# Weight tiles prepared in two operations of 512 columns, and TensorE waiting for the half it begins to use

## The chip, the cores and the metric

One core of one Trainium2 chip runs the whole program. The metric is the device time of one execution in microseconds. The kernel before takes 2354.76 us (median of 3 runs, 2353.51 to 2355.36).

## The reference, cut to what matters

Two transformer blocks on 256 tokens of width 1024, in fp32. The weights are read once each and everything else stays on the chip.

```python
# first block
proj = h @ w_in[l]                    # q, k, v, r, a_lr, su, sv, g_a, g_b
o = gla_chunked(q, k, v, log_a)       # gated linear attention, chunks of 64
merged = sigmoid(g_a) * o_gla + sigmoid(g_b) * o_sgu
x = x + gate1 * (merged @ w_out[l])
q = h2 @ peer_w_q[l]                  # 8 heads, two key sets, top 16 of 128 x 128
y2 = sum over chosen experts of  softmax(score) * gelu(h2 . peer_down[e]) * peer_up[e]
# second block, two layers, on 256 latent and 256 context tokens
p = h @ w_in_2[l]                     # three attention mixers
x = x + gt_a * rms(merge(attention) @ w_out_2[l])
x = x + gt_f * rms((silu(h @ w_gate) * (h @ w_up)) @ w_down)   # hidden width 2816
```

The modulation vectors (shift, scale, gate) are `silu(c) @ w_ada`, six widths of 1024 for each layer.

## The kernel before, in words

**Precision.** Each large product is computed from fp32 numbers that are split in two parts: `hi`, the number rounded to TensorE's faster fp32r format, and `lo`, the remainder. The product is the sum of three matmuls, hi*hi, hi*lo and lo*hi (`pairs`). So each weight tile must be split before TensorE can use it: ScalarE copies it into `hi` (`split_hi`, L819), and VectorE subtracts `hi` from the tile to get `lo` (`split_lo`, L1194).

**Weight tiles.** All weights come in 758 tiles of 128 partitions x 1024 columns (512 KB; eight tiles of the latent key projection have 640), in one list `ORDER`. 614 of them are split for TensorE; the other 144 are modulation weights, which VectorE multiplies itself (`times_c`). SyncE (SP) starts their transfers in order into `RAW`, a ring of 4 buffers: the transfer of tile n waits until tile n - 4 has both halves done (`hi` and `lo`, L669). The split tile goes to `SPL`, a ring of 3 buffers: `split_hi` waits for the landing of the tile and until TensorE has used split tile k - 3 (`used`). `split_lo` waits for `hi`.

**Order.** Every engine walks through the same list of steps, `PLAN`, in its own program. Ahead of the steps that use a tile, ScalarE and VectorE prepare tiles up to two split tiles further (`LEAD = 2`, `prepare`), and then do their own part of the step (copies out of PSUM, activations, masks, norms). Both engines work strictly in this order, so work behind a preparation waits for it, and the other way round.

**TensorE** uses a split tile in three ways. `tok` (L1826; tokens in rows: projections, output products) takes a tile of four blocks of 256 columns: for each of two token halves, for each of four blocks k, three matmuls of 256 columns, 24 in all. `feat` (L1841; features in rows: expert down-projections, feed-forward input, queries) takes eight blocks of 128 columns, three matmuls of 256 token columns for each, 24 in all; the early expert tiles are taken in four steps of two blocks (`ks`). `second_product` (L1998; expert up-projections, feed-forward output) has for each of two token halves i, for each half h of the 1024 columns, three matmuls of 512 columns, 12 in all; it also waits for the split hidden activations in `WHL` (`hh` from ScalarE, `hl` from VectorE). Before a tile's first matmul TensorE waits for `hi` and `lo` of the tile. Semaphores count per engine and stage, so `hi` of a tile is a count of ScalarE's "ring" semaphore and `lo` one of VectorE's; a wait whose count has been passed already is left out (`Engine.wait_ge`).

**Stages**, in us of the profiled execution: modulation and the mixers of the first block to 300; queries, top-16 search and the first product of 90 expert tiles, whose results are written to HBM (`kept`), to 537; the gate matrices, one-hot products of VectorE and TensorE with more expert tiles between them, to 694; the second product of the kept expert tiles, with their activations read back by ScalarE's queue, to about 945; the other 38 expert tiles (both products) with the context's first projections, to 1210; then attention, output products and feed-forward of the two layers to the end.

Of the kernel before, what the change touches and what calls it, by code (L numbers as in the profile page):

```python
# [7 lines left out]
ALU = mybir.AluOpType  # L8
ACT = mybir.ActivationFunctionType
AX = mybir.AxisListType  # L10
F32 = mybir.dt.float32
# [352 lines left out]
def program(nc, dram, out_d, xs_d, as_d, vec_d, T):  # L364
    with ExitStack() as st:
# [5 lines left out]
        def v2(ap, a):  # L371
            return ap.rearrange("p (a b) -> p a b", a=a)
# [26 lines left out]
        def width(n):  # L399
            return ORDER[n][-1][1] - ORDER[n][-1][0]  # L400

        def raw(n):
            return RAW[:, (n % NRAW) * 1024:(n % NRAW) * 1024 + width(n)]

        def split(n):
            z = (SPLIT_NO[n] % NSPL) * 2048
            return SPL[:, z:z + width(n)], SPL[:, z + 1024:z + 1024 + width(n)]

        def pairs(a, b):
            return ((a[0], b[0]), (a[0], b[1]), (a[1], b[0]))  # L410
# [32 lines left out]
        for l in range(2):  # L443
            for s in range(2):
                m = MOD[:, 48 + 96 * l + 48 * s:96 + 96 * l + 48 * s]
                n = 16 * (2 + 4 * l + 2 * s)
# [178 lines left out]
        for l, s in ((0, 0), (0, 1), (1, 0), (1, 1)):  # L625
            m, q = mods[(l, s)], QS[(l, s)]
# [22 lines left out]
        def hid(key):  # L649
            w = (hidden[key] % 3) * 512  # L650
            return WHL[:, w:w + 256], WHL[:, w + 256:w + 512]
# [157 lines left out]
        def scalar_program(e):  # L809
            act = Engine(e, "act", T)  # L810

            def A(out, in_, func, *points, bias=0.0, scale=1.0, accum=None):
                if accum is None:
                    ins = e.activation(out, in_, func, bias=bias, scale=scale)  # L814
                else:
                    ins = e.activation(out, in_, func, bias=bias, scale=scale, accum_out=accum)  # L816
                ins.then_inc(*act.up(*points))

            def split_hi(n):  # L819
                act.stage = "ring"  # L820
                act.wait_ge(T.at("raw", n))
                k = SPLIT_NO[n]
                if k >= NSPL:
                    act.wait_ge(T.at("used", SPLITS[k - NSPL]))
                A(split(n)[0], raw(n), ACT.Copy, ("hi", n))

            def squares(x3, ss, junk, *points):
                for i in range(2):
# [330 lines left out]
            def prepare(chunks, done):  # L1159
                upto = min(max([done] + [lead(n) for n in chunks]), len(ORDER))  # L1160
                for n in range(done, upto):
                    if IS_SPLIT[n]:
                        split_hi(n)
                return upto
# [8 lines left out]
        def vector_program(e):  # L1173
            dve = Engine(e, "dve", T)

            def tt(out, a, b, op, *points):
                e.tensor_tensor(out, a, b, op).then_inc(*dve.up(*points))  # L1177
# [16 lines left out]
            def split_lo(n):  # L1194
                hi, lo = split(n)
                dve.stage = "ring"
                dve.wait_ge(T.at("hi", n))
                tt(lo, raw(n), hi.bitcast(F32), ALU.subtract, ("lo", n))

            doubles = []  # L1200

# [578 lines left out]
            def prepare(chunks, done):  # L1780
                upto = min(max([done] + [lead(n) for n in chunks]), len(ORDER))
                for n in range(done, upto):
                    if IS_SPLIT[n]:
                        split_lo(n)
                    else:
                        times_c(n)
                return upto
# [13 lines left out]
        def tensor_program(e):  # L1801
            pe = Engine(e, "pe", T)
# [12 lines left out]
            def mm(out, lhsT, rhs, start, stop, *points):  # L1815
                ins = e.matmul(out, lhsT, rhs, start=start, stop=stop, skip_group_check=True)  # L1816
                if points:
                    ins.then_inc(*pe.up(*points))
# [7 lines left out]
            def tok(key, b, Hs, n):  # L1826
                chunks = CHUNKS[key]
                for c, m in enumerate(chunks):
                    hi, lo = split(m)
                    pe.wait_ge(T.at("hi", m), T.at("lo", m))  # L1830
                    w = (v2(hi, 4), v2(lo, 4))
                    for i in range(2):
                        for k in range(4):
                            hs = [h[:, 4 * c + k, i * P:(i + 1) * P] for h in Hs]
                            for q, (x, y) in enumerate(pairs(hs, [v[:, k, :] for v in w])):
                                last = i == 1 and k == 3 and q == 2
                                done = [("used", m)] + [("full", key)] * (c == 1)
                                mm(b[:, i * n:(i + 1) * n], x, y, c == 0 and i == 0 and k == 0 and q == 0,
                                   c == 1 and k == 3 and q == 2, *(done if last else ()))

            def feat(m, out, Hs, *points, ks=range(8)):  # L1841
                hi, lo = split(m)
                pe.wait_ge(T.at("hi", m), T.at("lo", m))
                w = (v2(hi, 8), v2(lo, 8))
                for k in ks:
                    for q, (x, y) in enumerate(pairs([v[:, k, :] for v in w], [h[:, k, :] for h in Hs])):
                        last = k == 7 and q == 2
                        mm(out, x, y, k == 0 and q == 0, last, *((("used", m),) + points if last else ()))
# [39 lines left out]
            def qk(j):  # L1888
                b = take(("qk", j), MIX)
                for n, m in enumerate(CHUNKS[("qk", j)]):  # L1890
                    feat(m, b[:, n * 256:(n + 1) * 256], H[0], *((("full", ("qk", j)),) if n == 1 else ()))
# [10 lines left out]
            def project(kind):  # L1902
                def run(j):
                    key = (kind, j)
                    tok(key, take(key, MIX), H[0], 256)
                return run
# [55 lines left out]
            def wout(j):  # L1962
                pe.wait_ge(T.at("out", ("mT", 1, 1)))
                tok(("wout", j), take(("wout", j), MIX), H[0], 256)

            def wq(h):
                b = take(("wq", h), MIX)
                pe.wait_ge(T.at("hT", "h2", 1))
                for n, m in enumerate(CHUNKS[("wq", h)]):
                    feat(m, b[:, n * 256:(n + 1) * 256], H[0], *((("full", ("wq", h)),) if n == 1 else ()))  # L1970
# [26 lines left out]

            def second_product(key, m, banks, first, last, *points):  # L1998
                hi, lo = split(m)
                pe.wait_ge(T.at("hh", key), T.at("hl", key), T.at("hi", m), T.at("lo", m))  # L2000
                for i in range(2):
                    for h in range(2):
                        xs = [x[:, i * P:(i + 1) * P] for x in hid(key)]
                        ys = [y[:, h * 512:(h + 1) * 512] for y in (hi, lo)]
                        for q, (x, y) in enumerate(pairs(xs, ys)):
                            end = i == 1 and h == 1 and q == 2
                            mm(banks[2 * i + h], x, y, first and q == 0, last and q == 2,
                               *((("used", m), ("second", key)) + points if end else ()))

            def pe_(j, q):  # L2010
                b = take(("pe", j), EARLY) if q == 0 else ps("pe", j)
                feat(CHUNKS[("pe", j, 0)][0], b[:, 0:256], H[0], ("full", ("pe", j)), ks=range(2 * q, 2 * q + 2))
# [5 lines left out]
            def pu(j):  # L2018
                if j == SEQ[0]:
                    for c in range(4):  # L2020
                        take(("py", c), (c,))
                second_product(("peer", j), CHUNKS[("pu", j)][0], [ps("py", c) for c in range(4)], j == SEQ[0], j == P - 1,
                               *((("full", ("py",)),) if j == P - 1 else ()))
# [11 lines left out]
            def pj(l, s, j):  # L2035
                key = ("pj", l, s, j)
                b = take(key, PROJ[(l, s)])
                pe.wait_ge(T.at("hT", (l, s, "a"), 1))
                tok(key, b, H[s], 160 if j == 7 else 256)
# [89 lines left out]
            def fy(l, s, j):  # L2129
                if j == 0:  # L2130
                    for c in range(4):
                        take(("fy", l, s, c), (c,))
                second_product((l, s, j), CHUNKS[("fy", l, s, j)][0], [ps("fy", l, s, c) for c in range(4)], j == 0,
                               j == NF - 1, *((("full", ("fy", l, s)),) if j == NF - 1 else ()))
# [109 lines left out]
```

## Time and profile before

| | |
|---|---|
| median of 3 runs | 2354.76 us (2353.51 to 2355.36) |
| profiled execution, its device time | 2354.8 us |
| its span in the trace | 2353.1 us |
| TensorE busy / weight loads busy | 2133.9 (91%) / 1912.5 us (81%) |
| VectorE busy | 1701.2 us (72%) |
| ScalarE busy | 1132.4 us (48%) |
| split into `hi` on ScalarE, 614 operations | 644.6 us |
| split into `lo` on VectorE, 614 operations | 742.4 us |
| DMA, mean | 188 GB/s |

The span is from the first to the last instruction of the program. Busy times of engines overlap. A matmul's duration in the trace contains its way through the array, so matmuls follow each other faster than their durations say (256 columns have a mean of 286 ns and follow at less than half of that), and a busy TensorE is not TensorE at its peak. "Idle before" is the time an engine stood still ahead of an instruction, with the instruction or transfer that ended the wait. In the rows L814 is ScalarE's plain activation helper, L1177 VectorE's two-operand helper, L1816 TensorE's matmul helper, L672 the transfer of a weight tile.

### The profile page before, as it was taken

How to read it: one execution, taken by the hardware profiler on the slowest of the kernel's cores; microseconds unless marked ns; L12 is line 12 of the kernel's file. 1: busy time of each engine (PE TensorE's matmuls, PEld its weight loads, DVE VectorE, ACT ScalarE, POOL GpSimd, SP SyncE). 2: the span in 40 equal slices, each digit the busy share in tenths (PEclk: the TensorE clock that was granted, in tenths of full speed). 3: DMA queues.
4: the chain of work that ended last, by engine and by line, in shares of the span. 5: the costliest groups of instructions: out<-in, count | busy, mean ns of one | idle time of the engine just before them, and what ended most of it. 6: DMA issues, size and time to landing. Idle time of an engine off the chain costs nothing.

```text
span 2353.1 us, 37589 instructions
## 1 busy us (share of the span) xinstructions
PE 2133.9 (91%) x14571; PEld 1912.5 (81%) x14571; DVE 1701.2 (72%) x3238; ACT 1132.4 (48%) x1928; POOL 65.9 (3%) x83
## 2 busy tenths in 40 slices
PE   2998889999999999988987898899999998898998
PEld 2987789999997777877875576799989987667997
DVE  5667669889998777778875667578876676755555
ACT  2643444555555444544444555544444455454444
POOL 1000000000000000000001010000000000000000
PEclk9999989999999999999997998999999999998999
DMA  8648646664458788677851120467868764204664
GB/s 284 196 145 268 210 152 195 214 226 141 146 167 260 260 261 264 230 264 238 257 200 54 59 92 27 155 225 234 272 223 253 259 212 131 72 1 155 188 188 132
DMA packets 140015, 441.94 MB, mean 188 GB/s; under 512 B 15672, under 2 KB 38496, under 8 KB 139328
## 3 DMA queue, kind: packets, MB, share of 16 engines
q1 hardware_dynamic: 109440, 396.93, 52.3%
q10 hardware_dynamic: 25776, 23.97, 3.0%
q0 software_dynamic: 4624, 18.64, 2.3%
q8 instruction: 117, 1.92, 0.3%
q14 instruction: 58, 0.48, 0.1%
HBM read 425.72 MB, written 13.76 MB: 187 GB/s over the span
## 4 chain that ended last, share of the span: by engine, by line
PE 46%; DVE 16%; issue 11%; DMA 9%; ACT 5%; POOL 0%; ACTq 0%; DVEq 0%; POOLq 0%; SPq 0%
PE bk L1816 44%; DVE SPL L1177 4%; DMA TMP<-kept 4%; DMA RAW<-in_peer 3%; PE bk L1822 2%; DVE R L1177 2%; ACT SPL L814 2%; ACT R L816 2%; DVE RAW L1211 1%; DVE R L1186 1%; ACT R L814 1%; DVE TMP L1177 1%; DVE ST L1677 1%; DMA kept<-TMP 1%; DVE EXT L1211 1%
## 5 line engine op out<-in xcount | busy, mean ns | idle before, releaser
L1177 DVE TENSOR_TENSOR SPL<-RAW,SPL 128x1024 fp32r<-128x1024 f32 (+1 forms) x614 | 742.4, 1217 | 333.5 <-ACT SPL L814 332.1
L814 ACT ACTIVATE SPL<-RAW 128x1024 fp32r<-128x1024 f32 (+1 forms) x614 | 644.6, 1054 | 623.6 <-PE bk L1816 279.2
L1816 PE MATMUL bk<-HH,SPL 128*128 128x256 f32 x3840 | 737.4, 286 | 22.4 <-DVE SPL L1177 15.7
L1816 PEld LDWEIGHTS bk<-HH,SPL 128*128 128x128 f32 x3840 | 611.1, 191 | 30.6 <-issue 13.5
L1816 PE MATMUL bk<-SPL,WHL 128*128 128x512 f32 x2328 | 554.1, 392 | 16.4 <-DVE WHL L1177 11.0
L1816 PE MATMUL bk<-HL,SPL 128*128 128x256 f32 x1920 | 541.1, 282 | 0.0
L1816 PEld LDWEIGHTS bk<-SPL,WHL 128*128 128x128 f32 x2328 | 428.2, 188 | 110.8 <-issue 20.4
L1816 PEld LDWEIGHTS bk<-HL,SPL 128*128 128x128 f32 x1920 | 365.4, 190 | 2.5
L1816 PE MATMUL bk<-SPL,HH 128*128 128x256 f32 (+1 forms) x1664 | 300.7, 285 | 30.3 <-DVE SPL L1177 24.4
L1816 PEld LDWEIGHTS bk<-SPL,HH 128*128 128x128 f32 x1664 | 259.0, 193 | 39.7 <-issue 24.3
L814 ACT ACTIVATE R<-bk 128x256 f32<-128x256 f32 (+4 forms) x350 | 167.5, 499 | 211.4 <-PE bk L1816 177.1
L1816 PE MATMUL bk<-R 128*64 128x256 f32 (+8 forms) x944 | 216.2, 403 | 25.2 <-ACT R L814 15.9
L1816 PE MATMUL bk<-SPL,HL 128*128 128x256 f32 (+1 forms) x832 | 234.9, 282 | 0.0
L1816 PEld LDWEIGHTS bk<-R 128*64 128x64 f32 (+5 forms) x944 | 122.3, 175 | 89.9 <-issue 28.4
L1211 DVE CUSTOM_DVE_ANT_0 RAW<-RAW,TMP 128x1024 f32<-128x1024 f32 x144 | 174.7, 1220 | 14.9 <-DMA RAW<-in_ada 7.4
L1816 PEld LDWEIGHTS bk<-SPL,HL 128*128 128x128 f32 x832 | 160.7, 193 | 0.0
L1822 PE MATMUL bk<-cons,R 128*128 128x128 f32 (+1 forms) x626 | 101.3, 301 | 53.1 <-DVE R L1186 17.3
L1822 PEld LDWEIGHTS bk<-cons,R 128*128 128x128 f32 (+1 forms) x626 | 77.4, 152 | 84.7 <-issue 24.1
L1816 PE MATMUL bk<-HCH,SPL 128*128 128x256 f32 x704 | 130.5, 284 | 3.9 <-DVE SPL L1177 2.5
L816 ACT ACTIVATE R<-bk,ST 128x512 f32<-128x512 f32 (+1 forms) x120 | 73.2, 614 | 101.7 <-DVE ST L1677 101.6
L1816 PEld LDWEIGHTS bk<-HCH,SPL 128*128 128x128 f32 x704 | 111.4, 193 | 5.8 <-issue 3.6
L1816 PE MATMUL bk<-SPL,HCH 128*128 128x256 f32 (+1 forms) x512 | 97.5, 293 | 8.6 <-DVE HCL L1177 7.0
(139 smaller groups left out, 1889.6 us busy)
## 6 DMA issues: line engine op xcount, KB each, us to landing
RAW<-in_peer SPq DMA_DIRECT2D x256, 512.0 KB, 4.7
RAW<-in_ada SPq DMA_DIRECT2D x144, 512.0 KB, 4.8
RAW<-in_ffn SPq DMA_DIRECT2D x132, 512.0 KB, 4.2
RAW<-in_win SPq DMA_DIRECT2D x96, 512.0 KB, 4.8
RAW<-in_ffd SPq DMA_DIRECT2D x66, 512.0 KB, 4.4
RAW<-in_wout SPq DMA_DIRECT2D x32, 512.0 KB, 4.7
kept<-TMP ACTq DMA_DIRECT2D x88, 128.0 KB, 2.3
TMP<-kept ACTq DMA_DIRECT2D x66, 128.0 KB, 5.4
```

Of the source, the lines that this page charges most:

```text
L814: ins = e.activation(out, in_, func, bias=bias, scale=scale)
L816: ins = e.activation(out, in_, func, bias=bias, scale=scale, accum_out=accum)
L1177: e.tensor_tensor(out, a, b, op).then_inc(*dve.up(*points))
L1186: e.scalar_tensor_tensor(out=out, in0=a, scalar=s, in1=b, op0=op0, op1=op1).then_inc(*dve.up(*points))
L1211: e.tensor_tensor_reduce(out=raw(n) if last else spare[n in in_ext], in0=raw(n), in1=c, scale=1.0, scalar=0.0, op0=ALU.mult, op1=ALU.add, ...
L1677: e.tensor_reduce(stat(128 + n % 4, 1, s), ps(*key)[:, 0:256 if s else 512], AX.X, ALU.max, negate=True).then_inc(*dve.up(("max", l, s, n)))
L1816: ins = e.matmul(out, lhsT, rhs, start=start, stop=stop, skip_group_check=True)
L1822: ins = e.transpose(b[0:rows, n * P:(n + 1) * P], a, ident)
```

## The change

ScalarE copies a tile into `hi` in two operations, first the left half of the columns (signal `hi0`), then the right (signal `hi`, as before). VectorE subtracts in two operations, each after its half of `hi`, with the signals `lo0` and `lo`. TensorE waits for `hi0` and `lo0` ahead of the blocks that lie in the left half (k < 2 in `tok`, k < 4 in `feat`, h = 0 in `second_product`) and for `hi` and `lo` ahead of the others. In `tok` and `second_product` the second token half finds both waits passed. SyncE's wait and the release of `SPL` stay as they are.

```diff
--- before.py
+++ after.py
@@ -822,7 +822,9 @@
                 k = SPLIT_NO[n]
                 if k >= NSPL:
                     act.wait_ge(T.at("used", SPLITS[k - NSPL]))
-                A(split(n)[0], raw(n), ACT.Copy, ("hi", n))
+                w = width(n) // 2
+                A(split(n)[0][:, 0:w], raw(n)[:, 0:w], ACT.Copy, ("hi0", n))
+                A(split(n)[0][:, w:2 * w], raw(n)[:, w:2 * w], ACT.Copy, ("hi", n))
 
             def squares(x3, ss, junk, *points):
                 for i in range(2):
@@ -1194,8 +1196,11 @@
             def split_lo(n):
                 hi, lo = split(n)
                 dve.stage = "ring"
-                dve.wait_ge(T.at("hi", n))
-                tt(lo, raw(n), hi.bitcast(F32), ALU.subtract, ("lo", n))
+                w = width(n) // 2
+                for half in range(2):
+                    c = slice(half * w, (half + 1) * w)
+                    dve.wait_ge(T.at("hi" if half else "hi0", n))
+                    tt(lo[:, c], raw(n)[:, c], hi[:, c].bitcast(F32), ALU.subtract, ("lo" if half else "lo0", n))
 
             doubles = []
 
@@ -1827,10 +1832,10 @@
                 chunks = CHUNKS[key]
                 for c, m in enumerate(chunks):
                     hi, lo = split(m)
-                    pe.wait_ge(T.at("hi", m), T.at("lo", m))
                     w = (v2(hi, 4), v2(lo, 4))
                     for i in range(2):
                         for k in range(4):
+                            pe.wait_ge(*[T.at(n + "0" * (k < 2), m) for n in ("hi", "lo")])
                             hs = [h[:, 4 * c + k, i * P:(i + 1) * P] for h in Hs]
                             for q, (x, y) in enumerate(pairs(hs, [v[:, k, :] for v in w])):
                                 last = i == 1 and k == 3 and q == 2
@@ -1840,9 +1845,9 @@
 
             def feat(m, out, Hs, *points, ks=range(8)):
                 hi, lo = split(m)
-                pe.wait_ge(T.at("hi", m), T.at("lo", m))
                 w = (v2(hi, 8), v2(lo, 8))
                 for k in ks:
+                    pe.wait_ge(*[T.at(n + "0" * (k < 4), m) for n in ("hi", "lo")])
                     for q, (x, y) in enumerate(pairs([v[:, k, :] for v in w], [h[:, k, :] for h in Hs])):
                         last = k == 7 and q == 2
                         mm(out, x, y, k == 0 and q == 0, last, *((("used", m),) + points if last else ()))
@@ -1997,9 +2002,10 @@
 
             def second_product(key, m, banks, first, last, *points):
                 hi, lo = split(m)
-                pe.wait_ge(T.at("hh", key), T.at("hl", key), T.at("hi", m), T.at("lo", m))
+                pe.wait_ge(T.at("hh", key), T.at("hl", key))
                 for i in range(2):
                     for h in range(2):
+                        pe.wait_ge(*[T.at(n + "0" * (h == 0), m) for n in ("hi", "lo")])
                         xs = [x[:, i * P:(i + 1) * P] for x in hid(key)]
                         ys = [y[:, h * 512:(h + 1) * 512] for y in (hi, lo)]
                         for q, (x, y) in enumerate(pairs(xs, ys)):
```

## Rows read from the trace of the kernel before

**Rows 1.** Waits of TensorE, whole span: us in total, times, longest us

```profile
PE bk L1816 <- DVE SPL L1177: 45.1, 33, 5.3
...
PE bk L1816 <- DVE WHL L1177: 11.0, 15, 1.2
```

**Rows 2.** The same, stretches 60-178, 178-265, 1008-1210, 1490-1760 us, in this order

```profile
PE bk L1816 <- DVE SPL L1177: 4.3, 3, 2.8
...
PE bk L1816 <- DVE SPL L1177: 15.8, 11, 3.6
...
PE bk L1816 <- DVE SPL L1177: 8.6, 9, 3.2
...
PE bk L1816 <- DVE SPL L1177: 12.0, 6, 5.3
```

**Rows 3.** Busy times of stretches: us, busy us (instructions), TensorE clock, DMA share, GB/s

```profile
178.30:265.00 86.70, 67.66 (x528) 65.31 (x529) 65.62 (x98) 30.06 (x34) 0.00 (x0) 0.95 0.84 281
536.60:693.90 157.30, 155.68 (x1328) 155.24 (x1328) 155.07 (x545) 87.49 (x197) 0.00 (x0) 0.99 0.46 143
694.00:945.00 251.00, 240.72 (x1038) 193.08 (x1039) 194.26 (x323) 121.36 (x175) 0.58 (x1) 1.00 0.80 261
```

**Rows 4.** Groups by shape, VectorE then ScalarE: count, busy us, mean ns, idle before

```profile
L1177 DVE TENSOR_TENSOR SPL<-RAW,SPL 128x1024 fp32r<-128x1024 f32 x606 | 736.1, 1222 | 333.0 <-ACT SPL L814 331.6
...
L1177 DVE TENSOR_TENSOR WHL<-TMP,WHL 128x256 fp32r<-128x256 f32 x96 | 40.1, 418 | 8.5 <-ACT WHL L814 8.5
...
L1177 DVE TENSOR_TENSOR HL<-bk,HH 128x512 fp32r<-128x512 f32 x14 | 9.5, 690 | 7.6 <-ACT HH L814 7.5
...
L814 ACT ACTIVATE SPL<-RAW 128x1024 fp32r<-128x1024 f32 x606 | 638.8, 1058 | 619.5 <-PE bk L1816 275.1 <-DMA RAW<-in_peer 178.4 <-DMA RAW<-in_win 68.0
...
L814 ACT ACTIVATE WHL<-TMP 128x256 fp32r<-128x256 f32 x96 | 38.7, 403 | 1.9 <-DVE TMP L1177 1.8
...
L814 ACT ACTIVATE HH<-bk 128x512 fp32r<-128x512 f32 x14 | 8.2, 602 | 12.8 <-PE bk L1822 12.7
```

**Rows 5.** Timeline, two tiles in a row, VectorE and ScalarE: start, us, operation

```profile
1515.63 2.36 DVE L1177 TENSOR_TENSOR SPL<-RAW,SPL 128x1024 fp32r<-128x1024 f32 x2 [2.16 <-ACT SPL L814]
...
1741.67 1.98 ACT L814 ACTIVATE SPL<-RAW 128x1024 fp32r<-128x1024 f32 x2
```

**Rows 6.** Timeline, one turn of the ring of RAW buffers near 240 us

```profile
239.96 2.59 SPq L672 DMA_DIRECT2D RAW<-in_win  x2
...
244.43 1.06 ACT L814 ACTIVATE SPL<-RAW 128x1024 fp32r<-128x1024 f32 x1 [3.06 <-DMA RAW<-in_win]
...
245.53 1.23 DVE L1177 TENSOR_TENSOR SPL<-RAW,SPL 128x1024 fp32r<-128x1024 f32 x1 [0.29 <-ACT SPL L814]
...
246.83 0.33 SPq L672 DMA_DIRECT2D RAW<-in_win  x1
```

**Rows 7.** Chain of waits, expert stage: start, us, what

```profile
749.64 6.82 DMA TMP<-kept
...
761.00 1.14 DVE SPL L1177
...
762.81 1.14 DVE SPL L1177
...
764.31 7.04 DMA TMP<-kept
```

**Rows 8.** Timeline of TensorE at two stalls

```profile
1644.39 0.36 PE L1816 MATMUL bk<-HCH,SPL 128*128 128x256 f32 x1 [0.79 <-DVE SPL L1177]
...
1744.11 0.55 PE L1816 MATMUL bk<-HH,SPL 128*128 128x256 f32 x1 [5.26 <-DVE SPL L1177]
```

**Rows 9.** Chain of waits, inside one tile and over several

```profile
409.10 2.59 PE bk L1816 x22
...
409.10 22.50 PE bk L1816 x191
```

**Rows 10.** Page, part 4: chain that ended last, share by line

```profile
PE bk L1816 44%; DVE SPL L1177 4%; DMA TMP<-kept 4%; DMA RAW<-in_peer 3%; PE bk L1822 2%; DVE R L1177 2%; ACT SPL L814 2%; ACT R L816 2%; DVE RAW L1211 1%; DVE R L1186 1%; ACT R L814 1%; DVE TMP L1177 1%; DVE ST L1677 1%; DMA kept<-TMP 1%; 
```

## The prediction

> **What bounds the kernel now.** I read the waits of TensorE first, because its idle time is all that this change can give back. The reader is to see how small the sum is: before matmuls on the weight buffer TensorE sat idle 45.1 us, in 33 places, for the VectorE half of the preparation, and the longest was 5.3 us; 11.0 us more went to the split hidden activations (WHL) [rows 1]. Taken by stretch, the 45.1 us lie in four places: 4.3 us in 60 to 178 us, 15.8 in 178 to 265, 8.6 in 1008 to 1210, 12.0 in 1490 to 1760 [rows 2]. Elsewhere they hardly exist. The busy times by stretch come second [rows 3]: in 178 to 265 us TensorE works 67.66 of 86.70 us with the DMA engines at 0.84; in the gate stage (536.6 to 693.9) TensorE (155.68) and VectorE (155.07) both fill the 157.30 us; in 694 to 945 TensorE has 240.72 of 251.00. Third, the prices of the operations by shape [rows 4] and of two in a row [rows 5]; fourth, the ring of weight buffers [rows 6] and the chain of waits in the expert stage [rows 7].
>
> **Prices.** VectorE's subtraction of a weight tile takes 1222 ns for 1024 columns, the same subtraction into WHL 418 ns for 256, so 1.047 ns a column and 0.69 us for 512; the 128x512 subtraction into HL, with one operand in PSUM, took 690 [rows 4]. Two of 1024 in a row end 2.36 us after the start, so the second starts 2.36 - 1.22 = 1.14 us after the first [rows 5]; 1024 columns are 1.07 of it, and 0.07 us is what each operation costs an engine that never waits. ScalarE: 1058 ns and 403 ns give 0.853 ns a column and 0.62 us for 512 (the 128x512 copy out of PSUM took 602) [rows 4]; two in a row end after 1.98 us [rows 5], the second starts 0.94 us in, 0.87 are columns, again 0.07. Each of 614 tiles thus adds 0.07 us to a saturated VectorE or ScalarE, 43 us in all on each, most of it beside TensorE's work.
>
> What it buys, from the landing of a tile. Before: 1.06 + 1.22 = 2.28 us to the first matmul. After: first half 0.62 + 0.69 = 1.31, so **0.97 us earlier**, if both engines stand idle. The second half comes at about 0.62 + 0.62 + 0.69 = 1.93 us, because VectorE's second operation starts 0.62 after its first; so the whole tile, and with it the RAW buffer, is free 0.35 us earlier. The products on the first half last 0.7 us in the shortest case (six of 256 columns at 0.118 us [rows 9], or three of 512 at 240.72 / 1038 = 0.232 [rows 3]), which brings TensorE to 2.0: the second half is there just in time. Where VectorE comes late to the tile (its turn in program order, not ScalarE, holds it), only 1.22 - 0.69 = 0.53 us is gained and the buffer comes 0.07 later.
>
> The added wait in TensorE's stream stands between matmuls. 22 matmuls inside one tile took 2.59 us and 191, over at least seven boundaries with exactly such waits on both semaphores, 22.50: 0.118 us each both times [rows 9]. I take zero for a satisfied wait; below zero it can't be, since a wait that is met starts nothing sooner, and the upper bound is what the rounding of 0.118 could hide in a tile of 24, some 0.02 us each, 12 us over 614. Queued behind a waiting TensorE are only its own later matmuls, and behind them the release of the weight buffer (used). ScalarE's new operation waits for nothing. VectorE's second wait (hi) is met wherever VectorE is the late one. SP still waits for the second halves, and the order of DMAs stays.
>
> **The sum by stretch.**
>
> 60 to 178 us: three stalls, 4.3 us [rows 2]. They give 0.53 + 0.97 + 0.6 = 2.1; VectorE's own chain follows, so I carry half: **-1.0** (0 to -2.1).
>
> 178 to 265 us: this is a ring. The DMA leaves at 239.96, ScalarE starts at 244.43 on its landing, VectorE at 245.53, and at 246.83 the next DMA leaves into the freed buffer [rows 6]: 6.87 us a turn, of which the change shortens 0.35. Some ten turns fit in: 3.5 us; on turns where VectorE is held by the modulation products nothing comes, and the DMA engines at 0.84 may land later. **-2.5** (+0.7, every turn 0.07 longer, to -4.5 with a first half 0.97 earlier once).
>
> Gate stage: 1328 matmuls, 512 of them gates, leave 816 / 24 = 34 tiles. VectorE at 155.07 of 157.30 [rows 3] is the partner that has its own work back to back: 34 x 0.07 = **+2.4** (0 to +2.4).
>
> 694 to 945 us: the chain of waits runs through VectorE and the reload of the kept activation without touching TensorE: a reload of 7.04 us starts at 764.31, once VectorE has passed the tile subtractions at 761.00 and 762.81; the one before started at 749.64 [rows 7]. Such a turn is 14.7 us long, 17 in the stretch. Between them VectorE also waits once for ScalarE's copy into WHL, which stands behind a tile's copy. Two subtractions at 0.07 and one ScalarE copy at 0.07 are 0.21 a turn, 3.6 us; TensorE waits last for WHL here, so the first half gives nothing. Part of the turns is bound by TensorE: **+2.5** (0 to +3.6).
>
> 1008 to 1210 us: nine stalls, 8.6 us [rows 2], in a ring like the first. I count each as one that VectorE's turn decides, since the modulation products stand between the tiles: 9 x 0.53 = 4.8 at best, less where the next DMA does not follow, **-3.0** (0 to -4.8).
>
> 1490 to 1760 us: six stalls, 12.0 us [rows 2], separated by stretches in which TensorE never waits, so what is gained stays. The largest: ScalarE reaches the tile at 1741.67 [rows 5], TensorE starts at 1744.11 [rows 8]. Four such at 0.97 and two that VectorE's turn decides (as I take it of the 0.79 us before 1644.39 [rows 8]) at 0.53 are 4.9; one of them is followed by a normalisation on VectorE: **-4.0** (-2 to -4.9).
>
> The rest: in the two attention stages tile work delays VectorE's own by 0.07, and where it follows ScalarE it is over 0.35 earlier: 0, within 1 either way. Of the 45.1 us [rows 1] some 4 lie outside the four stretches; the last of them may give **-0.5**.
>
> Total -1.0 - 2.5 + 2.4 + 2.5 - 3.0 - 4.0 - 0.5 = **-6.1 us**. The profiled execution took 2354.8 us (span 2353.1 and 1.7 around it), the median is 2354.76: 2348.7 us.
>
> A rule speaks against the change. The Trainium skill, "VectorE: DVE Perf Modes", in its section on the TRN2 errata, says that SBUF latency is exposed between instructions, so that many small tiles pay it per tile, and advises 512 elements or more; its formula for an fp32 tensor_tensor gives 691 ns at 512 columns, with which the 690 of rows 4 agrees. The Trainium skill's "Perfetto Trace Analysis" puts the part that keeps the engine busy at about 60 ns on VectorE and 93 on ScalarE for SBUF operands; an estimate from these two figures makes the gate stage 34 x 0.06 = 2.0 us and the expert stage 17 x (0.06 + 0.06 + 0.093) = 3.6 us slower.
>
> **Rivals.**
> Gains given back (0.28): the rings of 178 to 265 and 1008 to 1210 are set by the DMA engines, which stand at 0.84 [rows 3], and earlier issues only land later; the stalls move. Against: the ring's DMA took 4.5 us from 239.96, with idle share left. Then -4.0 - 0.5 + 2.4 + 2.5 = +0.4: 2355.2.
> VectorE's fixed cost wins (0.17), the slower side: one mechanism, 0.07 us for every tile subtraction that stands in a VectorE that is never ahead. The chain of waits has tile subtractions for 4% of the span [rows 10], 94 / 1.14 = 82 of them: 82 x 0.07 = +5.8 with none of the stalls shortened: 2360.6. It decides as soon as less than 5.8 us of TensorE's idle time is recovered. This is the errata rule of the Trainium skill's VectorE page, with the row's 0.07 for its price. For it: VectorE is full in the gate stage and on the chain in the expert stage. Against: 45.1 us of stalls stand ready.
> The extra wait is not free (0.05): 614 at 0.02 us are 12 us against -6.1: 2360.7. It would show in every stage in which TensorE never waits.
>
> **Numbers.** Forecast 0.50 (2348.7; its own range 2343 to 2350), given back 0.28, VectorE 0.17, the wait 0.05. A measurement of this kernel tells about 0.2%, 4.7 us, from no change, so "faster" is below 2350.1 and "slower" above 2359.5: 0.50, 0.28 and 0.22. The good bounds of all stretches together (-2.1 - 4.5 - 4.8 - 1 - 4.9 - 0.5, no cost in gate and expert stage) would be -17.8, 2337.0; that all come at once is unlikely, and about half of that distance beyond the forecast, 2341.5, leaves one case in ten below. Upward the range reaches to VectorE's case, 2360.5, and leaves the dear wait out.
>
> **What would show it.** Right: TensorE's wait for VectorE's weight half falls from 45.1 to 25 to 32 us; the turn near 240 us falls from 6.87 to about 6.5; the last stage keeps its length; the gate stage grows from 157.3 to about 159.7 and the expert stage by 2 to 3 us. VectorE's tile operations show 0.69 us, 1228 of them, and its busy total is 45 to 95 us up (0.08 a tile back to back, 0.16 with a gap between the halves). Wrong: a turn still at 6.87 (the DMA engines set it); the gate stage unchanged (TensorE was the bound there); more than 0.118 us a matmul over a tile's middle in stages without a stall (the wait costs); the stall at 1744.11 not 0.9 us earlier relative to the tile's ScalarE start.

## The result, and the profile after

Over six runs each, the change took 2339.49 us (2332.48 to 2343.22) and the kernel before 2355.51 us: a ratio of 0.9931 [0.9913, 0.9950]. Two further comparisons of the same kernel gave 0.9956 and 0.9940. The mean of the three is 0.9942, **-13.6 us**. The forecast was -6.1 us: the sign was right, and the gain was more than twice that. The median of the first comparison lies 2 us below the range of 2341.5 to 2360.5 us.

The profiled execution of after spans 2332.8 us, 20.3 less than before's. Not all of that is the change. The page of after, part 1, and the mean granted clock of TensorE:

```profile
PE 2127.7 (91%) x14571; PEld 1906.5 (82%) x14571; DVE 1741.1 (75%) x3852; ACT 1189.7 (51%) x2542; POOL 65.8 (3%) x83
...
die 0 (median of its cores): 2332.8 us, clock 0.968
```

TensorE's busy time was 2133.9 us before, so span less busy is 219.2 us of idle before and 205.1 after: 14.1 us. The other 6.2 us are busy time, and they go with the clock (0.964 before). How far that goes without any change in the kernel can be seen from both_whole (below), which was profiled twice, at clock 0.972 with 2122.4 us busy and at 0.964 with 2133.8. Idle time scatters too: 219.2 to 228.4 us (mean 223.8) in the five profiles of kernels that have whole tiles in all stretches with stalls (before twice, and rest_only, kept_only and quiet_only below), 205.1 to 213.8 (mean 209.0) in three profiles of the change. So I compare stretches over several profiles.

The waits of TensorE, whole span (us in total, times, longest), which answer to [rows 1]:

```profile
PE bk L1821 <- DVE SPL L1179: 33.1, 27, 3.7
...
PE bk L1821 <- ACT SPL L814: 1.7, 2, 1.6
```

The second line, a wait for ScalarE's half of a tile, belongs to the weight tiles as well; it was 0.5 us before. The waits for the split activations (WHL) fell from 11.0 us [rows 1] to 3.5; another profile of the change has 7.3.

The waits for VectorE's half of the tile by stretch, as [rows 2], with the windows moved to the same work (60-178, 178-265, 1000-1200, 1480-1745 us):

```profile
PE bk L1821 <- DVE SPL L1179: 5.0, 5, 1.5
...
PE bk L1821 <- DVE SPL L1179: 14.3, 10, 3.7
...
PE bk L1821 <- DVE SPL L1179: 3.8, 4, 2.2
...
PE bk L1821 <- DVE SPL L1179: 7.2, 4, 3.7
```

In the two later stretches the stalls fall from 20.6 us to 11.0 (with the waits for ScalarE's half from 21.1 to 12.6); in the first two stretches they hardly move (20.1 to 19.3). The groups by shape, VectorE then ScalarE, answering to [rows 4]:

```profile
L1179 DVE TENSOR_TENSOR SPL<-RAW,SPL 128x512 fp32r<-128x512 f32 x1212 | 783.0, 697 | 251.5 <-ACT SPL L814 244.5
...
L814 ACT ACTIVATE SPL<-RAW 128x512 fp32r<-128x512 f32 x1212 | 695.5, 625 | 565.8 <-PE bk L1821 253.1 <-DMA RAW<-in_peer 159.6 <-DMA RAW<-in_win 64.9
```

The durations were forecast well: 697 ns against 0.69 us, 625 against 0.62. VectorE's busy total rose by 39.9 us, a little under the forecast 45 to 95; ScalarE's rose by 57.3 (1132.4 to 1189.7), or 0.093 a tile instead of 0.07. The last figure of VectorE's row matters most. It waited 331.6 us for ScalarE's `hi` before [rows 4] and 244.5 after, 87 us less. The forecast quoted that row for its 1222 ns and passed over its idle column.

The stall that the forecast singled out [rows 5, 8], in the timeline of after (start, us, operation):

```profile
1722.41 2.18 ACT L814 ACTIVATE SPL<-RAW 128x512 fp32r<-128x512 f32 x4
1723.06 1.29 DVE L1179 TENSOR_TENSOR SPL<-RAW,SPL 128x512 fp32r<-128x512 f32 x2 [1.04 <-ACT SPL L814]
...
1723.90 0.55 PE L1821 MATMUL bk<-HH,SPL 128*128 128x256 f32 x1 [3.69 <-DVE SPL L1179]
```

From ScalarE's start to the first matmul it is 1.49 us, against 1744.11 - 1741.67 = 2.44 before: 0.95 us, as forecast. But TensorE's wait fell by 5.26 - 3.69 = 1.57. The other 0.6 us were won before the tile: VectorE came to the normalisation ahead of it that much earlier, relative to TensorE's last matmul before the stall. In the same lines four copies of ScalarE end after 2.18 us where two whole ones took 1.98 [rows 5]: 0.10 us more for a tile.

### The profile page after: what moved, and what is told of

Same layout as the page of the kernel before. It is cut to its first block, busy times and chain, and to the rows that moved or that the text cites. A ratio compares the mean times of both kernels' runs of the same rounds, so it can differ in the third digit from the quotient of the medians.

```text
span 2332.8 us, 39431 instructions
## 1 busy us (share of the span) xinstructions
PE 2127.7 (91%) x14571; PEld 1906.5 (82%) x14571; DVE 1741.1 (75%) x3852; ACT 1189.7 (51%) x2542; POOL 65.8 (3%) x83
## 4 chain that ended last, share of the span: by engine, by line
PE 53%; DVE 13%; issue 10%; DMA 6%; ACT 5%; POOL 0%; ACTq 0%; DVEq 0%; POOLq 0%; SPq 0%
PE bk L1821 51%; DVE SPL L1179 3%; DMA TMP<-kept 2%; DMA kept<-TMP 2%; PE bk L1827 2%; DMA RAW<-in_peer 2%; DVE R L1179 2%; ACT R L816 2%; DVE R L1188 1%; ACT SPL L814 1%; ACT R L814 1%; DVE ST L1682 1%; DVE RAW L1216 1%; DVE TMP L1179 1%; DVE EXT L1216 0%
## 5 line engine op out<-in xcount | busy, mean ns | idle before, releaser
L814 ACT ACTIVATE SPL<-RAW 128x512 fp32r<-128x512 f32 (+1 forms) x1228 | 702.0, 623 | 569.6 <-PE bk L1821 256.9
L1179 DVE TENSOR_TENSOR SPL<-RAW,SPL 128x512 fp32r<-128x512 f32 (+1 forms) x1228 | 789.9, 694 | 251.9 <-ACT SPL L814 244.8
L1216 DVE CUSTOM_DVE_ANT_0 RAW<-RAW,TMP 128x1024 f32<-128x1024 f32 x144 | 174.9, 1221 | 14.2 <-ACT TMP L814 7.4
L1185 DVE TENSOR_SCALAR TMP<-cons,TMP 128x128 f32<-128x128 f32 x256 | 112.1, 489 | 1.4 <-PE bk L1821 1.1
```

The lines of the kernel that those rows point to most:

```text
L1185: e.tensor_scalar(out, a, s1, s2, op0, op1).then_inc(*dve.up(*points))
L1216: e.tensor_tensor_reduce(out=raw(n) if last else spare[n in in_ext], in0=raw(n), in1=c, scale=1.0, scalar=0.0, op0=ALU.mult, op1=ALU.add, ...
```

## The experiments

Each was timed in turn with the kernel before; times are medians, ratios stand with their 95% interval. "Whole" is a tile prepared in one operation per engine with both signals on it, so that TensorE's waits stay as in the change; "halves" is a tile as the change has it. Most kernels are made by one predicate:

```diff
             def split_hi(n):
+                if whole(n):
+                    A(split(n)[0], raw(n), ACT.Copy, ("hi0", n), ("hi", n))
+                    return
...
             def split_lo(n):
+                if whole(n):
+                    dve.wait_ge(T.at("hi", n))
+                    tt(lo, raw(n), hi.bitcast(F32), ALU.subtract, ("lo0", n), ("lo", n))
+                    return
```

**Which part of the mechanism pays.** The forecast's theory was that TensorE starts on a half. The rival: the two engines overlap on a tile, and TensorE's early start matters little.

whole_wait keeps the halves on both engines, and TensorE waits for the whole tile:

```diff
-  pe.wait_ge(*[T.at(n + "0" * (k < 2), m) for n in ("hi", "lo")])
+  pe.wait_ge(*[T.at(n, m) for n in ("hi", "lo")])
```

> Both halves are prepared in two operations each, as in the changed kernel, but TensorE waits for the whole tile ahead of its first matmul. Theory A (the earlier start of TensorE on the first half carries the gain, 0.97 us or 0.53 us a stall): most of the gain goes, some 4 to 8 us of it stay (the rings turn 0.35 us faster), ratio to before 0.997 or 0.998. Theory B (the gain is the pipelining of ScalarE and VectorE, which frees buffers earlier and lets work behind the tile start earlier): some 12 to 16 us stay, ratio 0.993 to 0.995. Both expect the gate stage 2.4 us longer than before.

Measured: 2346.2 us, 0.9969 [0.9952, 0.9985].

no_overlap keeps the halves and TensorE's early start, but VectorE waits for the second half of `hi` before its first operation:

```diff
-  dve.wait_ge(T.at("hi" if half else "hi0", n))
+  dve.wait_ge(T.at("hi", n))
```

> Both engines work in two operations and TensorE waits by halves, as in the changed kernel, but VectorE starts on a tile only when ScalarE has finished both halves. It is the complement of whole_wait (0.9969 there). Theory O (the engines' overlap carries two thirds: VectorE is blocked 0.35 to 0.43 us less at each tile, and its work behind the tile, which frees buffers, comes earlier; TensorE's early start adds a third): some 3 to 5 us of gain are left, ratio 0.998, and the stretch from 946 to 1207 us, 3 to 6 us shorter in all kernels with overlap, is back within 1.5 us of before. Theory S (the early start of TensorE carries nearly all): most is left, ratio 0.996 or lower.

Measured: 2366.6 us, 1.0055 [1.0039, 1.0072], **slower than before**.

hi_whole (ScalarE copies in one operation, VectorE subtracts in two) and lo_whole (ScalarE in two, VectorE in one after both, so both waits of TensorE end together) take one engine's cut away:

```diff
-  A(split(n)[0][:, 0:w], raw(n)[:, 0:w], ACT.Copy, ("hi0", n))
-  A(split(n)[0][:, w:2 * w], raw(n)[:, w:2 * w], ACT.Copy, ("hi", n))
+  A(split(n)[0], raw(n), ACT.Copy, ("hi0", n), ("hi", n))
```

```diff
-  for half in range(2): ...
+  dve.wait_ge(T.at("hi", n))
+  tt(lo, raw(n), hi.bitcast(F32), ALU.subtract, ("lo0", n), ("lo", n))
```

> ScalarE copies a tile in one operation, as before; VectorE subtracts in two after it, and TensorE waits by halves. TensorE can start 0.53 us earlier than before on each tile, VectorE pays 0.07 us a tile or, where it had been idle before the tile, 0.08. If the 13 us of no_overlap are mainly VectorE's, this one is 5 to 10 us slower than before, 1.002 to 1.004; if the early start of 0.53 us is worth what the forecast put on it (6 us and more), it is equal or faster, 0.998 to 1.000.

> Only ScalarE's copy is made in two operations; VectorE subtracts in one, after both, and TensorE's waits for the first half are met only with the second. The first matmul then comes 0.07 us later than before, not 0.97 earlier. If the gain is the overlap of the two engines and TensorE's early start, nothing of it is left and 0 to 4 us are lost: ratio 1.000 to 1.002. If ScalarE's shorter operations alone helped (its own other work could start sooner), some 3 us of gain would stay.

Measured: hi_whole 2360.44 us, 1.0035 [1.0019, 1.0051]; lo_whole 2357.29 us, 1.0014 [0.9999, 1.0029]. VectorE's wait for `hi` in whole_wait, no_overlap, hi_whole and lo_whole, in this order (us in total, times, longest; the last from the idle column of its group):

```profile
DVE SPL L1179 <- ACT SPL L814: 249.8, 210, 5.1
```

```profile
DVE SPL L1179 <- ACT SPL L814: 323.7, 283, 5.2
```

```profile
DVE SPL L1177 <- ACT SPL L814: 317.3, 273, 5.4
```

```profile
L1179 DVE TENSOR_TENSOR SPL<-RAW,SPL 128x1024 fp32r<-128x1024 f32 x606 | 736.8, 1223 | 340.6 <-ACT SPL L814 339.2
```

Only where both engines are cut and overlap does the row fall from 332 us to about 250, and only there is the kernel faster. The overlap is worth the distance between no_overlap and the change, 1.0055 - 0.9942 = 1.1% or some 27 us. TensorE's early start, whole_wait against the change, is worth 0.27% or 6 us, and this small difference is hardly more than the intervals allow. Without the overlap the extra operations cost more than the early start brings: +13 us, although each adds only some 0.07 us to VectorE and 0.10 to ScalarE. The waits of TensorE in no_overlap:

```profile
PE bk L1821 <- DVE SPL L1179: 38.7, 26, 5.5
...
PE bk L1821 <- ACT SPL L814: 6.8, 6, 2.1
```

Read alone, 38.7 us looks like a gain over the 45.1 of [rows 1]. But 6.8 us of waits for ScalarE's half have appeared where there were 0.5, so TensorE waits 45.5 us for weight tiles, as before (45.6). The early start moved the wait from one engine to the other.

Where the 13 us went is known in part only. The profile of no_overlap has 224.9 us of idle TensorE, within the 219.2 to 228.4 of the kernels with whole tiles, and 2138.7 us of busy time, where those have 2126.3 to 2133.9. Its timed runs show a mean granted clock of 0.965 beside 0.968 in the runs of before. Between runs of the kernel before, a clock lower by 0.001 goes with some 0.5 to 1.5 us, so by that estimate 2 to 5 of the 13 us are in the clock. Whether the lower clock follows from the kernel or only stood beside it, no run shows. The gain of the change itself is not in the clock: in the two later comparisons its timed runs have 0.967 and 0.969, and those of before beside them 0.968 both times.

**The two costs that the forecast counted.** In the gate stage VectorE is full; in the expert stage the chain runs through VectorE. gate_whole makes the gate stage's 34 tiles whole, not_kept the 90 tiles of the second products of the kept experts (88 of them with an activation that is read back), both_whole both; kept_only has halves in those 90 alone:

```diff
+ GATE_FROM = PLAN.index(("g", 0))
+ GATE_TILES = {CHUNKS[s][0] for s in PLAN[GATE_FROM:] if s[0] == "pe" and s[2] == 0}
+ def whole(n):   # both_whole
+     return n in GATE_TILES or (STEP_OF[n][0] == "pu" and STEP_OF[n][1] < NA)
```

> All tiles in halves but the 34 or so that stand among the gate matrices. If VectorE is the bound there, the stage is back at 157 us and the kernel 2.4 us faster than the changed one, ratio to before 0.992; if TensorE were the bound, nothing moves.

> The complement: all tiles in halves but the 88 of the kept experts' second product. Theory A expects 1 to 4 us less time than the changed kernel, ratio to before 0.991 or lower; theory B 2 to 3 us more than the changed kernel, ratio 0.994; theory C the changed kernel's time, 0.993.

> Only the 88 tiles of the second product of the kept experts are prepared in halves, all others whole, as before. Theory A (VectorE's fixed cost on the chain of reloads, as the prediction had it): 1 to 4 us slower than before, the stretch from 694 us on longer by that. Theory B (the change shortens this stage, as the profile of the changed kernel shows with 2.6 us): 2 to 3 us faster than before. Theory C (the stage varies from run to run by its reloads, and the profile showed one draw): within 2 us of before, and its profile differs from the timed mean.

> All tiles in halves but the 34 among the gate matrices and the 88 of the kept experts' second product, the two stages in which VectorE's extra operations find no stall to shorten. If each extra operation costs 0.07 us where VectorE's chain sets the pace: 2.4 us of the gate stage and up to 3.6 us of the expert stage come back against the changed kernel, ratio to before 0.990 to 0.993, and 0.002 below after_again. If the expert stage is indifferent: 2.4 us alone, 0.001 below.

Measured: gate_whole 2340.45 us, 0.9955 [0.9937, 0.9973]; not_kept 2343.91 us, 0.9962 [0.9947, 0.9978]; kept_only 2354.7 us, 1.0012 [0.9997, 1.0027]; both_whole 2338.99 us, 0.9937 [0.9916, 0.9959], and again 2337.1 us, 0.9921 [0.9904, 0.9938]. No single ratio tells these terms from the change. The stage itself does. From the first gate matmul to the end of the last, busy times of before and after (columns as in [rows 3]):

```profile
536.61:690.88 154.27, 154.27 (x1318) 154.03 (x1319) 153.34 (x542) 85.62 (x192) 0.00 (x0) 0.99 0.46 142
```

```profile
527.97:684.67 156.70, 156.70 (x1318) 154.86 (x1319) 155.62 (x576) 88.75 (x225) 0.00 (x0) 0.99 0.44 139
```

VectorE's busy time rises by 2.3 us for 34 tiles (0.067 each; 0.07 was forecast) and the stage by 2.4 between the two kernels. In gate_whole it is back to 155.11 us. Over the profiles of several kernels the stage measures 154.2 to 155.5 us where both engines have whole tiles (eleven profiles) and 156.3 to 157.5 where VectorE has halves (seven): +1.9 us in the mean.

The expert stage is not resolved. The chain of waits of after, a stretch that answers to [rows 7]:

```profile
743.89 6.99 DMA TMP<-kept
...
755.50 1.21 DVE SPL L1179 x2
...
757.07 5.75 DMA TMP<-kept
```

A tile is two operations of together 1.21 us where it was one of 1.14, again 0.07. The chain still passes through VectorE and a reload, but one reload takes 6.99 us and the next 5.75. Beside that scatter 0.2 us a turn can't be seen: from the first tile to the start of the 88th it is 249.8 to 255.6 us in the profiles, with halves and with whole tiles alike, and 244.3 in one profile (joint, below, whole tiles). kept_only, 1.0012, would allow the forecast +2.5 us as well as none.

quarters takes both_whole and cuts its halves once more, with a wait of TensorE for each quarter:

> Four operations of 256 columns on each engine and TensorE waits by quarters (by halves in the second products), in the tiles that both_whole has in halves; the gate tiles and the kept experts' second product whole. Against both_whole the first quarter comes 0.49 us earlier (0.40 + 0.42 for 0.62 + 0.69), the whole tile about as early, and each engine pays 0.14 us more a tile. If early starts are worth it, 2 to 5 us faster than both_whole, ratio 0.992; if the extra 0.14 on engines that do not wait eats it, within 2 us of both_whole or slower, ratio 0.994 to 0.996.

Measured: 2344.12 us, 0.9957 [0.9940, 0.9974]. Its waits:

```profile
PE bk L1838 <- DVE SPL L1192: 15.9, 12, 4.2
...
PE bk L1838 <- ACT SPL L823: 15.1, 11, 3.2
```

TensorE's stalls on VectorE's half fall to 15.9 us from 35.4 in both_whole, but those on ScalarE's half rise from 1.9 to 15.1: together 31.0 after 37.3. VectorE waits 53 us less for `hi` (194.1 after 247.0); the time doesn't follow. At 256 columns the finer grain gives no more than the added operations take.

**Where the gain lies.** quiet_only has halves in the 90 tiles used from 273 to 464 us (queries and top-16 search, which the forecast's sum left out) and from 1207 to 1485 us (the first attention stage, which it put at zero); stalls_only in the 219 tiles of the stretches with stalls; joint in both groups, less three tiles of the kept experts; rest_only in 184 of those that are left.

```diff
+ def whole(n):   # quiet_only
+     return not (104 <= n < 161 or 437 <= n < 470)
+ def whole(n):   # stalls_only
+     return not (n < 104 or 321 <= n < 437 or 470 <= n <= 573)
```

> Only the 90 tiles used in the searches of the first block (273 to 464 us) and in the first attention stage (1207 to 1500 us) are in halves, where TensorE hardly ever waits for a tile; all others whole. Forecast's theory (nothing to gain without such a stall): 1.000, within 0.0005. Theory Q (VectorE stands blocked on ScalarE's copy there too, and its own norms and reductions behind it come 0.35 us earlier): 3 to 5 us faster, 0.998 to 0.999.

> Only the 219 tiles of the four stretches with stalls (up to 265 us, 946 to 1207, 1500 to 1744 us) are in halves, all others whole. The forecast's sum for these is 1.0 + 2.5 + 3.0 + 4.0 = 10.5 us, ratio 0.9955. If the surplus of the change lies here, 14 to 17 us, 0.993 to 0.994; if it lies in the quiet stages, 0.995 to 0.996.

> Halves in the first 161 tiles and in tiles 321 to 573 alone (these are the 219 tiles of stalls_only and the 90 of quiet_only together, 50 to 464 us and 946 to 1744 us), whole everywhere else. Theory A (the gain lies in these stretches and needs both groups, because a lead won in one is kept only if the next doesn't lose it): about as both_whole, 0.9929 +- 0.001 (2337). Theory B (the parts add): stalls_only -4.5 and quiet_only -0.2 us make about 0.998 (2349). Theory C (the gain of both_whole over these two lies in the tiles left out here): also about 0.998, and rest_only then shows the missing 0.5%.

> Halves only in the tiles that joint leaves whole, without the gate tiles and the kept tiles. Theory A and B: nothing, 1.000 (2354), as the profiles show no difference from 1744 us on. Theory C: 0.995 (2342).

> stalls_only again (halves in the 219 tiles of the four stretches with stalls, whole elsewhere). Stage by stage the profiles of nine kernels with halves in these tiles, against five without, put about -13 us on them (-0.7, -2.0, -0.7, -4.5 and -5.0 us), which is 0.9945; the first comparison gave 0.9981 [0.9965, 0.9997]. Theory B (the parts add, the first was low): 0.994 to 0.996. Theory A (the parts need each other): 0.998 again.

Measured: quiet_only 2351.54 us, 0.9999 [0.9984, 1.0013]; stalls_only 2348.03 us, 0.9981 [0.9965, 0.9997], and again 2347.46 us, 0.9972 [0.9959, 0.9984]; joint 2337.86 us, **0.9934** [0.9912, 0.9956]; rest_only 2352.92 us, 1.0002 [0.9985, 1.0019].

joint has all of the gain with half of the tiles. rest_only has none, although VectorE waits less for `hi` in it, too:

```profile
DVE SPL L1191 <- ACT SPL L823: 295.7, 256, 5.3
```

That is 36 us below before for nothing. So VectorE's idle time is no price list either. My reading is that it pays only where TensorE later waits for something that VectorE does; no run isolates that.

To place the gain I took from every profile the start of the same matmuls at the borders of the stretches and compared the kernels that have halves in a stretch with those that have whole tiles there (4 to 11 profiles on each side; the four kernels that alter the mechanism, and quarters, left out). In us, with the standard error of the difference:

| stretch of before | forecast | halves less whole |
|---|---|---|
| 0 to 50 | not counted | -0.7 (0.4) |
| 50 to 178 | -1.0 | -2.0 (0.2) |
| 178 to 273 | -2.5 | -0.8 (0.8) |
| 273 to 464, queries and search | not counted | -1.1 (0.3) |
| 464 to 679, with the gate stage | +2.4 | +1.0 (0.6) |
| 679 to 946, expert stage | +2.5 | +0.7 (1.5) |
| 946 to 1207 | -3.0 | -4.4 (0.5) |
| 1207 to 1485, first attention stage | 0 | -2.5 (1.0) |
| 1485 to 1744 | -4.0 | -5.1 (0.3) |
| 1744 to the end, with the second attention stage | -0.5 | +0.7 (1.0) |
| sum | -6.1 | -14.2 (2.4) |

The sum meets the -13.6 us of the comparisons. Its parts do not add up as well. By the table stalls_only should give -13 us; its two comparisons say -5.5. quiet_only should give -3.6; its comparison says -0.2, with an interval from -3.8 to +3.1. joint, by the table -16.6, gives -15.5, so the quiet tiles, worth nothing alone, are worth some 10 us beside the stall tiles. The table rests on single executions and the groups differ in more than one stretch, so I don't read it finer than this. That the gain of the stall tiles is partly lost again when the tiles between them are whole would explain all three. The traces do not bear it out stretch by stretch: the profile of joint is 17 to 23 us shorter than those of stalls_only, but most of that lies from 679 to 946 us and from 1744 us on, where these kernels have whole tiles, and it is one of the shortest of joint's eleven runs. The question **stays open**.

**Repeats.**

> The changed kernel once more, on the chip and against the runs of before that the other kernels of this set get. The first comparison gave 0.9931. If the spread from run to run (2332 to 2343 us) is one of draws in the expert stage, the ratio comes out between 0.992 and 0.996, and the 88 tiles of the kept experts, 249.8 us in the first profile, take 250 to 256 us in this one.

> The kernel before against itself, for a second profile of it. Its ratio is 1.000 within 0.002. The 88 tiles of the kept experts took 252.5 us in the first profile: if the stage varies by draws, 251 to 256 now; if it is fixed, 252.5 within 0.5. The gate stage, whose bound is VectorE's own work, is 154.0 within 0.5 both times.

Measured: after_again 2344.54 us, 0.9956 [0.9940, 0.9972]; after_third 2340.32 us, 0.9940 [0.9924, 0.9955]; before_again 2353.9 us, 0.9996 [0.9976, 1.0015]. The best kernel is both_whole, 0.9929 in the mean of two, some 3 us below the change; their intervals overlap.

## Why the prediction was wrong

**Prices of the operations: right for VectorE, low for ScalarE.** 697 and 625 ns and VectorE's 0.07 us are the forecast's numbers. ScalarE's added operation costs 0.10 us where two tiles follow back to back, not 0.07. The forecast had it from the slope between 256 and 1024 columns, with 0.87 us taken for 1024.

**Satisfied waits at zero: right.** The starts of consecutive matmuls of `tok` that follow without a gap at full clock lie 117.8 ns apart before and 117.6 after (some 5300 pairs each). The third rival is out; the 184 tiles of rest_only cost nothing either.

**The ring of 178 to 265 us, -2.5: wrong.** The forecast took one turn of 6.87 us [rows 6] and expected 6.5. That turn was the shortest of its row: the last six take 7.38 us in the mean before, 6.99 after, but over the profiles with whole tiles 7.35 and with halves 7.29. The issues of the last two turns in after:

```profile
226.96 3.21 SPq L672 DMA_DIRECT2D RAW<-in_win  x2
...
234.14 3.12 SPq L672 DMA_DIRECT2D RAW<-in_win  x2
...
241.22 2.83 SPq L672 DMA_DIRECT2D RAW<-in_win  x2
```

The turns are 7.18 and 7.08 us. Here the first rival holds as far as the preparation goes: in no_overlap, where a whole tile is ready no sooner than before, the same six turns take 7.26 us. Something other than the tile's preparation sets the ring. The DMA engines at 0.84 are the likely one, which is argued and not shown, as no run took them away. The second ring, 946 to 1207, gave -4.4 and not back.

**The gate stage, +2.4: right** in place and sign, a little large (+1.9).

**The expert stage, +2.5: neither confirmed nor refuted.** The 0.07 us is in the chain, but the reloads beside it vary by more than a microsecond each, and over the stage the table has +0.7 with a standard error of 1.5. A chain of one execution was read as if its reload times were fixed.

**What can be gained: this step failed.** The forecast's first paragraph took the 45.1 us that TensorE waits for tiles as the list of what can be gained, and priced each stall by how much sooner TensorE starts on the first half (0.97 or 0.53 us). The work that stands behind a tile in VectorE's program was left at nothing, or as "VectorE's own chain" at less than that. The runs showed the reverse weight. With TensorE's early start taken away (whole_wait) 0.9969 is left, more than half of the gain; with the overlap of the two engines taken away (no_overlap) the gain turns into +13 us. VectorE's wait for ScalarE on tiles fell from 332 to 245 us in the change, and the norms, activations and hidden halves queued behind a tile can come earlier by it. The 0.6 us won ahead of the stall at 1744.11 is the one place where this was followed in a trace.

**The stall stretches, each discounted: too small.** 50 to 178, 946 to 1207 and 1485 to 1744 were forecast at -8.0 and gave -11.5. From 1485 to 1744 the table has -5.1; the one profile of whole_wait, where TensorE gets nothing early, still has -3.8 against the same five profiles, and that of no_overlap, where TensorE starts early without the overlap, only -0.6. From 946 to 1207 whole_wait has -7.1 and no_overlap +2.7.

**The stages at zero.** The first attention stage, forecast at "0, within 1 either way", has -2.5 (1.0) in the table; the second, inside the last row, shows nothing clear (+0.7, 1.0). The stretch from 273 to 464 us, for which the sum had no term, has -1.1 (0.3). But quiet_only, with halves there alone, is at 0.9999. So these stages add to the gain only beside the others, if at all, and that part is open.

**The numbers.** Against -11.0 of gains and +4.9 of costs, the table shows -16.6 and +2.4. TensorE's stalls on VectorE's half fell from 46.5 us (mean of the five profiles with whole tiles there) to 33.6 (three profiles of the change), just outside the forecast 25 to 32. That fall, 12.9 us, is near the time won, but it is no sum of the parts: whole_wait has 33.9 us of the same stalls and half of the gain.

**The rivals.** That VectorE's fixed cost wins was wrong for halves with an overlap and right in sign without it: no_overlap is +13 us and hi_whole, with VectorE's operations alone cut, +8. 614 tiles at 0.07 us would allow 43. The Trainium skill's "VectorE: DVE Perf Modes", in its section on the TRN2 errata, advises tiles of 512 elements or more. The runs agree: 512 columns with an overlap gained 0.58%, and 256 gave 0.9957 where 512 in the same tiles gave 0.9929. Whether cutting 1024 into 512 gains or loses depended here on what the second engine did meanwhile.

## What to carry to other kernels

When one engine must finish a tile before a second may start on it, read the second engine's idle column for the first: that is what cutting the tile in two can shorten, and work queued behind the tile can gain from it, not only the consumer that the tile feeds. The column is an upper bound and no price: 36 us less of it gave nothing in rest_only. In this kernel a cut on one engine alone paid the extra operations and kept the wait (1.0035 and 1.0014), so cut both or neither. When a tile has two signals, add up the consumer's waits for both before calling one of them shorter. Price costs and gains over several profiles or stretches before subtracting them, since single turns (6.87 against a mean of 7.38 us) and single reloads (5.75 and 6.99 us) scatter by more than the 0.07 us at stake.

## What was not expected of the hardware

TensorE's busy time for the same 14571 matmuls ran from 2116.0 us (joint, granted clock 0.970) to 2140.6 (hi_whole, 0.963), and in two profiles of one kernel from 2122.4 to 2133.8. That is as much as the effect itself. A comparison of two profiled executions, -20.3 us here, would have overstated the change by half. The idle time of that pair, -14.1, came out near the -13.6 of the timed runs by luck: the second profile of the kernel before has 227.9 us of idle, 8.7 more than the first.

A stall costs more than its idle time, and the forecast had no term for that. TensorE had waited 3.26 us for a tile before 1517.01 us. The 24 matmuls on it ran at a granted clock of 0.50, the lower of the two levels (1.2 GHz):

```profile
1517.00:1522.10 5.10, 5.09 (x24) 0.50 0.60 200
```

The 24 on the tile from 254.20 us, at 1.00, took 2.83. Counted over all 256-column matmuls on weight tiles that follow without a gap, the low clock adds 36.1 to 44.6 us in the five profiles with whole tiles and 32.3 to 37.3 in the three profiles of the change, 6 us less in the mean. So a part of what the change gains can come from fewer matmuls at the low clock behind stalls; no run separates it.
